# A fused two-block kernel: filter taps on a finer grid, one wait ahead of the down projection, a transpose two chunks earlier

**Profiler page.** The page is one execution under the profiler, slowest core; times in us unless marked ns, Lnnn a source line. Parts: engine busy times, 40 slices in busy tenths (PEclk is TensorE's granted clock), DMA queues, the critical chain, the costliest instruction groups (busy, mean ns, idle before and its releaser), DMA issues.

```text
span 1934.5 us, 24098 instructions
## 1 busy us (share of the span) xinstructions
PE 1796.1 (93%) x9352; PEld 1414.5 (73%) x9352; DVE 1032.7 (53%) x1223; ACT 751.5 (39%) x1218; POOL 947.5 (49%) x754
## 2 busy tenths in 40 slices
PE   4999999998999999999898899999978999999676
PEld 2677999874758888877587677777847888888554
DVE  4498544237375555300544667665565666666454
ACT  3452766213133333201322555555153444343522
POOL 4353677600839999989245321234624444444121
PEclk8899999799999999999999999999989999999878
DMA  4121000225122323332311100000131111111101
GB/s 175 44 89 64 2 1 2 96 80 215 65 90 87 108 87 107 132 109 87 120 66 44 44 23 1 23 22 29 68 133 44 44 45 44 44 44 50 38 1 44
DMA packets 18573, 126.15 MB, mean 65 GB/s; under 512 B 2065, under 2 KB 2065, under 8 KB 4017
## 3 DMA queue, kind: packets, MB, share of 16 engines
q1 hardware_dynamic: 17760, 119.62, 16.9%
q10 hardware_dynamic: 720, 5.24, 0.8%
HBM read 122.76 MB, written 2.10 MB: 65 GB/s over the span
## 4 chain that ended last, share of the span: by engine, by line
issue 40%; PE 32%; POOL 20%; DVE 5%; ACT 2%; DMA 1%; POOLq 0%; SPq 0%; ACTq 0%; DVEq 0%
POOL w_hi L547 11%; POOL w_lo L539 5%; PE banks L1035 4%; POOL cacc L571 4%; PE banks L1014 3%; PE banks L628 2%; PE banks L630 2%; PE banks L629 2%; PE banks L641 2%; PE banks L896 1%; PE banks L901 1%; PE banks L897 1%; DMA raw<-in_stream 1%; PE banks L984 1%; DVE mrs L2036 1%
## 5 line engine op out<-in xcount | busy, mean ns | idle before, releaser
L547 POOL TENSOR_TENSOR w_hi<-raw,der 128x512 fp32r<-128x512 f32 x300 | 344.6, 1159 | 622.4 <-PE banks L1158 232.7
L539 POOL TENSOR_TENSOR w_lo<-raw,w_hi 128x512 fp32r<-128x512 f32 x336 | 469.1, 1408 | 73.6 <-ACT w_hi L1282 73.6
L628 PE MATMUL banks<-h_hi,w_hi 128*128 128x512 f32 x592 | 237.0, 400 | 17.3 <-DVE h_lo L1847 11.6
L629 PE MATMUL banks<-h_lo,w_hi 128*128 128x512 f32 x592 | 232.0, 392 | 0.0
L630 PE MATMUL banks<-h_hi,w_lo 128*128 128x512 f32 x592 | 232.0, 392 | 0.0
L1155 PE MATMUL banks<-h_hi,w_hi 128*128 128x512 f32 (+1 forms) x384 | 147.5, 384 | 4.3 <-DVE h_lo L2308 3.7
L628 PEld LDWEIGHTS banks<-h_hi,w_hi 128*128 128x128 f32 x592 | 112.0, 189 | 50.3 <-issue 14.2
L1156 PE MATMUL banks<-h_lo,w_hi 128*128 128x512 f32 (+1 forms) x384 | 131.8, 358 | 0.0
L630 PEld LDWEIGHTS banks<-h_hi,w_lo 128*128 128x128 f32 x592 | 112.0, 189 | 23.7
L629 PEld LDWEIGHTS banks<-h_lo,w_hi 128*128 128x128 f32 x592 | 112.3, 190 | 23.3 <-issue 1.2
L1759 ACT ACTIVATE dP<-banks,der 128x768 f32<-128x768 f32 x64 | 57.7, 902 | 170.9 <-DVE der L2343 170.9
(11 more groups left out here) (415 smaller groups left out, 4144.5 us busy)
## 6 DMA issues: line engine op xcount, KB each, us to landing
raw<-in_stream SPq DMA_DIRECT2D x84, 1024.0 KB, 4.8
ada_raw<-in_ada_w SPq DMA_DIRECT2D x24, 1024.0 KB, 4.9
xT<-in_x_t SPq DMA_DIRECT2D x2, 1024.0 KB, 6.4
xT<-in_x_t ACTq DMA_DIRECT2D x1, 2048.0 KB, 7.7
out_t<-z SPq DMA_DIRECT2D x8, 256.0 KB, 2.1
ctxT<-in_ctx_t ACTq DMA_DIRECT2D x1, 1024.0 KB, 4.7
rope<-in_ropes ACTq DMA_DIRECT2D x2, 512.0 KB, 3.4
ctx<-in_ctx_t ACTq DMA_DIRECT2D x1, 1024.0 KB, 4.9
```

Of the source, the lines that this page charges most:

```text
L539: return pool.tensor_tensor(w_lo[:, half, part(i), :], raw_tiles(half)[:, part(i), :], w_hi[:, half, part(i), :], ALU.subtract)
L547: pool.tensor_tensor(w_hi[:, half, part(i), :], raw_tiles(half)[:, part(i), :], one, ALU.mult).then_inc(hi_done, 1)
L628: pe.matmul(banks[b][:, :], hi, rhs_hi[:, k, :], start=(at_k == 0), stop=False)
L629: pe.matmul(banks[b][:, :], hi, rhs_lo[:, k, :], start=False, stop=False)
```

**Timings so far.**

- time, median of 3 runs: 1937.53 us (1936.25 to 1937.65)
- the profiled execution: its time, its span: 1936.25 us, 1934.5 us
- TensorE busy: 1796.1 us, 93% of the span
- GpSimd / VectorE / ScalarE busy: 947.5 / 1032.7 / 751.5 us
- mean granted TensorE clock: 0.963 of full

**Reference program.**

```python
# first block, mixer: a recurrence over tokens in 8 heads, beside a causal filter of 31 taps
y = _wkv7(r, decay, k, v, -kk, kk * a)               # S = S*w + (S a) b^T + v k^T ; y = S r
c = u[..., :512] * jax.nn.sigmoid(u[..., 512:])
c = _causal_dwconv(c, cconv_w, cconv_b)              # 31 taps, each channel by itself
mix = jnp.concatenate([rwkv_out, c], -1) @ w_out
# first block, feed-forward part
hid = _causal_dwconv(h @ ffn_up, ffn_conv_w, ffn_conv_b)
gate, up = hid[..., :2816], hid[..., 2816:]
f = (jax.nn.gelu(gate, approximate=True) * up) @ ffn_down
# second block, second layer: attention with the difference of two softmaxes, 8 heads
o = o1 - lam * o2
```

**Patch.**

1. `SHORT` goes from 13 to 12: VectorE does one tap fewer for j = 0 and for j = 1, and `ADDED` has 98 entries.
2. ScalarE's taps are no longer issued in groups of four. Each of the 20 copies of a pair (all but DI and DIT) is a slot; after slot s of the whole stage, floor(98 s / 76) taps have been issued. So each single copy is followed by one tap, and by two after 22 of the first 76 slots. A tap now also stands between the copies of head 0 and head 1 of a step, and behind MV, Y0, W and U. Two taps follow, among others, the first-of-pair copies of G1 and G3 (c = 0), G5 (c = 1), G2 (c = 2) and G4 (c = 3), the last W copy of c = 0 and 1, and the first LT copy of c = 1. The last slots (W and U of c = 3) get none.
3. In the down projection TensorE waits once, ahead of the loop, for all 22 activations.
4. In the difference attention the fourth turn stands ahead of chunk 26 instead of 28, and the fourth product with the values ahead of chunk 28 instead of 30. The others stay.

```diff
-    SHORT = 13
+    SHORT = 12
...
+        pe.wait_ge(act_ready, FT)
         with pe.Fori(0, 2) as i:
...
                     if k == 0:
                         pe.wait_ge(down_free, 4 * i + (m + 1))
-                    if m == 0:
-                        pe.wait_ge(act_ready, k + 1)
...
-        TURN_AT, VALUES_AT = (8, 14, 20, 28), (10, 16, 22, 30)
...
-                if c in TURN_AT:
-                    diff_turn(h, TURN_AT.index(c))
-                if c in VALUES_AT:
-                    diff_values(h, VALUES_AT.index(c))
+                if c >= 8 and c % 6 == 2:
+                    diff_turn(h, (c - 8) // 6)
+                if c >= 10 and c % 6 == 4:
+                    diff_values(h, (c - 10) // 6)
...
-        next_tap = 0
+        next_tap = slots = 0
         for c in range(CT):
             for step in ACT_STEPS:
                 for e in range(2):
                     unit(c, e, step)
-                if step == "LT" or step[0] == "G":
-                    for i in range(next_tap, next_tap + 4):
-                        tap(i)
-                    next_tap += 4
+                    slots += step not in ("DI", "DIT")
+                    while next_tap < min(len(ADDED), slots * len(ADDED) // (2 * CT * (len(ACT_STEPS) - 2) - 4)):
+                        tap(next_tap)
+                        next_tap += 1
```

**Outcome.** The kernel now needs 2.4% more time.

The changed kernel takes 1986.70 us (median of 4 timed runs, 1977.0 to 1987.4) against 1937.59 us for the kernel before on the same chip (4 runs, 1936.25 to 1938.8): ratio 1.0242, 95% interval 1.0209 to 1.0274, 49 us slower.

What follows compares the result with a forecast made beforehand. TensorE was taken to bound the kernel, 93% busy and full in the unit stage. Terms 19.5 (taps) - 3 + 8.6 + 11.6 + 9 = 45.7 us on the median's 1937.5 gave 1983, stated as 1982, range 1954 to 2004.

Steps and rivals of the forecast that it cites:

- edit 1: Ahead of the unit stage: two fewer VectorE taps gain nothing, since VectorE stands idle there anyway; 0 us.
- G rounds: Unit stage: taps between the heads' G copies make the second 0.2 or 0.8 us late, felt by TensorE; 7.2 us.
- MV to G1: Unit stage: ScalarE's added taps delay the G1 copy 1.0 us per pair, 1.6 in the last; 4.6 us.
- pair boundaries: Unit stage, pair starts: taps around W, U and LT delay VectorE's MT and TensorE's RK; 7.7 us.
- hand-over: Unit stage to chunk loop: adds end earlier, TensorE starts sooner, a late modulation load limits the gain; -3 us.
- down projection with its clock: Down projection: TensorE idles 6.8 us for all activations, then loses 1.8 us to half clock; 8.6 us.
- early turn: Attention, ahead of chunk 26: TensorE waits 1.65 us for `Pd` in each of 7 heads; 11.6 us.
- clock at the new idle places: Three pair boundaries and seven heads: the clock falls at half of these ten, 1.8 us each; 9 us.
- The adds bound the stage: Rival, unit stage: GpSimd's adds bound it, so evenly spread taps shorten it by 30 us; 1927 us, 3%.
- The taps find cover: Rival, unit stage: copies start earlier or P has slack, so the moved taps cost nothing; 1958 us, 11%.
- The clock falls everywhere: Rival: it falls at all ten new idle places and four times at G1, 25 us; 2000 us, 14%.
- The early turn doesn't stall: Rival, attention: `Pd` is ready, so the turn's cost and its clock falls are gone; 1964 us, 7%.

Runs made afterwards that it cites:

- between1: Kernel before, same 96 taps, but one of each four put between the two heads' G copies and three behind the second: ratio 1.0014.
- between2: Kernel before, same 96 taps, but two of each four put between the two heads' G copies and two behind the second: ratio 1.0075.
- taps_only: Changed kernel with the down projection and the attention turn put back, leaving only the tap count and tap placement changed: 1962.77 us, ratio 1.0147.
- early_end: Kernel before with the last group of four taps, behind the last pair's G5, removed and five taps instead of four behind each LT: ratio 0.9971.
- pair_edge: Kernel before with taps moved only at the three pair boundaries (behind W and U, between the LT copies), none between G copies: ratio 1.0103.
- turn25: Kernel before with the fourth attention turn ahead of chunk 25 and its product with the values ahead of chunk 28: ratio 1.0111.
- turn26: Kernel before with the fourth attention turn ahead of chunk 26 and its product with the values ahead of chunk 28: ratio 1.0046.
- turn27: Kernel before with the fourth attention turn ahead of chunk 27 and its product with the values ahead of chunk 29: ratio 1.0006.
- ada_only: Kernel before with SyncE issuing the first two modulation loads ahead of the last two weight loads: ratio 0.9997.
- taps_second: taps_only with the taps issued only behind the second head's copy of each step: ratio 1.0112.

**Why the prediction was right or wrong.**

Forecast 1982 (1954 to 2004), measured 1986.7; forecast difference 45.7, measured 49.1 in the medians and 50.1 between the spans without the start. The likeliest case took place, and the runs on edits 1 and 2, 3, and 4 add up: 26.8 + 12.0 + 8.7 = 47.5 us. Its terms:

| step | forecast | measured |
|---|---|---|
| edit 1 | 0 | the wait ahead of the stage is 1.62 us, before 1.61 |
| G rounds | 7.2 | 7.1 (15 x 0.20 + 5 x 0.81, between1 and between2) |
| MV to G1 | 4.6 | 3.5 (1.17 + 1.09 + 1.25); 4.1 in taps_only |
| pair boundaries | 7.7 | 6.7 (7.3 less the 0.6 of before) |
| hand-over | -3 | -2.1 (-1.3 of wait, -0.8 in the chunk loop) |
| down projection with its clock | 8.6 | 8.9 (6.9 of wait; 7.5 + 1.4 in the stages), and 1.3 behind it |
| early turn | 11.6 | 11.9 |
| clock at the new idle places | 9 | 12 to 14, all in the unit stage |

**Edit 1 and the G rounds: right.** The two tap operations that VectorE no longer does ahead of the stage gave nothing; no run has edit 1 alone, but TensorE's wait there is as long as before. A copy 0.2 us late is felt in full, 0.20 us a round. It shows in no list of waits, only in the P step.

**MV to G1: right in three pairs, wrong in the last.** I had 1.6 us for the pair with six taps; there is no wait. The clock was down in that pair until 348.8, so TensorE itself was late for G1. In taps_only, where the clock was back 3 us earlier, the wait was 0.99. I had added costs that can't both fall due.

**Pair boundaries: right in place and releaser, 1 us high.** The waits are 2.84, 2.24 and 2.24 us against 2.8, 2.2 and 2.2; but these contain the 0.21 that was there, which I had called gone. The 0.5 us for the tap between the first pair's LT copies didn't come: no wait stands ahead of that RK, where the clock was at 0.50 a little before.

**Hand-over: mechanism right, size a little high.** The first chunk starts 0.53 us behind the start of the last U copy (0.38 us long), released by it. The clock stayed up, the load was late, the gain was eaten, as forecast; of "1 to 4 us" 0.8 were left. I had SyncE's issue some 2 us earlier; it came 16.0 us behind the first chunk, against 17.0 before, as GpSimd's splits start only after its last add. early_end, where they start earlier, kept 3.5.

**Down projection: right**, 6.89 against 6.8, and nothing came back. The clock's part is 0.6 + 1.4 = 2.0 against 1.8. The 1.3 us more between the stage and the attention loop I had not foreseen; their cause is open.

**Early turn: right in the sum, by two errors of 0.2.** The idle time is 1.48 and not 1.65, the head 1.70 longer. No product with the values waits.

**The clock: this step failed, though its sum looks near.** I had ten places, half of them falling, 1.8 us each. In fact the three pair boundaries fell, all of them, and none of the seven heads; and a fall cost 3.6 to 4.7 us. By windows it is 13.6 us, part of it idle time; by subtraction, 30.1 - 7.1 - 3.5 - 6.7 + 1.3 = 14.1. In taps_only the same subtraction gives 29.2 - 7.1 - 4.1 - 6.7 + 1.3 = 12.6, with 23.9 us at 0.50 behind RK's waits; pair_edge gives 11.7. Two things were wrong: I treated all idle times of 1.5 to 3 us as one kind, and priced a fall by the stretch behind the 7.08 us wait, where it ended after 3.6 us, not by the earlier trace rows, where it lasted 24 us of small matmuls. Too many falls at too low a price came out near the measured loss; that is luck.

Where the clock fell and where it held, in the fourteen profiled executions together (a fall is counted from the start of the wait to 3 us behind its end):

| TensorE's wait, ahead of | us | clock fell |
|---|---|---|
| first product of the unit stage | 1.6 | 12 of 14 |
| RK, at a pair boundary | 2.07 to 2.84 | 12 of 12 |
| P of G1 | 0.47 to 1.77 | 0 of 11 |
| chunk loop | 1.8 | 7 of 7 |
| chunk loop | 0.56 to 0.73 | 0 of 7 |
| last turn of heads 0 to 6 | 0.44 to 1.66 | 0 of 21 |
| last turn of heads 0 to 6 | 2.55 to 2.72 | 2 of 7 |
| the turns of the last head | 1.39 to 2.42 | 40 of 56 |

The two lines of the chunk loop have the same matmuls behind them, and only the longer wait brings the fall. But length alone doesn't decide. Waits of about the same length fell 12 of 12 times ahead of RK and 2 of 7 ahead of the turn in heads 0 to 6, where the work behind differs (64-row and 128x64 products against 128x512 products). The turns of the last head are the same six transposes, but the projections that fill the other heads are gone: there the clock fell 40 of 56 times behind mostly 1.7 to 1.8 us, with more waits close by. Both speak for a part of the work around the wait; no run changes that work alone, so it stays an inference. And the first line is one instruction stream and one wait with both outcomes, so my row for 1.61 us was one draw of several.

The first line also shows a fall that costs nothing. In between1 the clock held there, and TensorE waited 1.10 us for VectorE at the first pair's RK instead, where the kernel before has no wait:

```profile
196.00:198.00 2.00, 1.61 (x21) 1.41 (x19) 1.39 (x4) 2.00 (x5) 0.12 (x1) 1.00 0.03 8
```

```profile
198.71 1.53 PE L773 MATMUL banks<-eR,Q 64*128 64x128 f32 x14 [1.10 <-DVE Gt L1962]
```

turn25, where it held too, has the same unit stage as before, 161.54 us in both, and before had the fall.

The page I had weighed, the Trainium skill's TensorE: Matmul & The Clock Gate, section "HAM oscillation — how this bites in real kernels", tells of a kernel that waits some 3 to 5 us for a DMA between its bursts of matmuls. That is longer than any of the ten new waits, so that all ten would fall was my extension and not what it says. Waits of that length or longer stand ahead of the first modulation block (4.46 to 8.62 us, in six kernels) and of the down projection (6.89 us, in two), and there the traces agree with the page: the clock is at 0.50 behind all eight.

**The rivals.** "The adds bound the stage" is refuted: 98 adds spread evenly, the stage 30 us longer. "The taps find cover" too: 0.20 us for one tap between two G copies, 0.81 for two. "The clock falls everywhere" was true of three of its fourteen places, the pair boundaries; not of G1, not of the heads. "The early turn doesn't stall" is refuted by turn26 and turn27, 1.04 us per chunk.

**What to carry to other kernels.**

Judge an in-order helper engine by the distance between two of its results that the full engine takes one after the other, not by its share of busy time: ScalarE was free for 12 of 40 us, and still a tap between two copies went straight onto the end. Price a wait by what the clock does behind it in that stage; waits of 2 to 3 us cost a third more than their own length in the attention loop (23.9 us for 18.0 in turn25) and about three times it in the unit stage (17.8 us for 6.1 in pair_edge). When a stall is removed, look for the next late thing before counting the gain: taps that end early and a load that starts early were worth 5.4 and about nothing alone, and 10 us together.

**What was not expected of the hardware.**

**The clock early in the kernel differs from run to run.** The unit stage starts at 187.8 to 188.0 us in the profiled executions of after, taps_only and ada_only and at 192.6 to 194.5 in the ten others and before, although up to there ada_only doesn't differ from before at all, and taps_second, which starts late, not from taps_only. The windows view of 60 to 90 us, the changed kernel first, then the kernel before:

```profile
60.00:90.00 30.00, 30.00 (x116) 19.60 (x115) 17.38 (x17) 14.29 (x20) 10.76 (x8) 1.00 0.20 71
```

```profile
60.00:90.00 30.00, 30.00 (x94) 17.32 (x93) 12.14 (x11) 11.90 (x17) 6.22 (x4) 0.83 0.19 70
```

TensorE is busy all 30 us in both. In the one below, the clock falls during the small low-rank products of L652; the third pair of products with 96 rows takes 1.12 us in after and 2.08 in before.

So the clock can fall with no idle time ahead of it in these rows, in one execution and not in another. The 5 to 6 us are as large as much of the scatter of the kernel before (1929.1 to 1941.5 us over all its runs), larger than several of the effects above, and it is why stage lengths of profiled executions stand beside the medians here.
